# Two-layer decoder trunk on one core: the latent projection in blocks of 384, 384 and 288 columns, turned in three groups, with another home for its third weight tile

### What does this kernel compute?

```python
MLA_HEADS, MLA_NOPE, MLA_ROPE, MLA_V, MLA_Q_LORA, MLA_KV_LORA = 16, 64, 32, 64, 768, 256

def rms_norm(x, g):
    y = x * lax.rsqrt(jnp.mean(x * x, axis=-1, keepdims=True) + 1e-6)
    return y * g

def mla_mixer(h, pos, w_in, q_norm_g, kv_norm_g, w_q_up, w_kv_up, w_out):
    B, S, _ = h.shape
    H = MLA_HEADS
    dk = MLA_NOPE + MLA_ROPE
    q_lat, kv_lat, k_pe = jnp.split(h @ w_in, [MLA_Q_LORA, MLA_Q_LORA + MLA_KV_LORA], axis=-1)
    q = (rms_norm(q_lat, q_norm_g) @ w_q_up).reshape(B, S, H, dk)
    q = jnp.concatenate([q[..., :MLA_NOPE], rope(q[..., MLA_NOPE:], pos, MLA_ROPE)], axis=-1)
    kv = (rms_norm(kv_lat, kv_norm_g) @ w_kv_up).reshape(B, S, H, MLA_NOPE + MLA_V)
    k_pe = rope(k_pe[:, :, None, :], pos, MLA_ROPE)
    k = jnp.concatenate([kv[..., :MLA_NOPE], jnp.broadcast_to(k_pe, (B, S, H, MLA_ROPE))], axis=-1)
    v = kv[..., MLA_NOPE:]
    ...   # causal softmax attention by head, then @ w_out

def reference(...):
    h = x
    for i in range(2):
        u = rms_norm(h, ln_mix_pre[i])
        m = nsa_mixer(u, ...) if i == 0 else mla_mixer(u, ...)
        h = h + rms_norm(m, ln_mix_post[i])
        u = rms_norm(h, ln_ffn_pre[i])
        h = h + rms_norm(swiglu(u, ffn_w_gate[i], ffn_w_up[i], ffn_w_down[i]), ln_ffn_post[i])
    return h
```

### What was edited?

The 1056 columns are projected in three blocks of 384, 384 and 256 + 32 columns, each with two weight tiles (four chunks of 128 rows in each), in six tiles where there were five. The latents are turned in groups of 3, 3 and 2 chunks: the first amid the second block, the second amid the third, the third after half of the first query up projection. The third tile's halves get the space of `part_hi` and `part_lo`, and it is split ahead of the norm at the layer's border and not behind it. The splits of three later tiles, the roots and their inverses, the rotation of the first queries and of the key move to other places in the order of ScalarE and VectorE, and TensorE waits for `mla_out` ahead of the turning of the keys. Blank lines and most unchanged lines are left out of the diff.

```diff
+IN_BLOCK = 384
+IN_WIDTHS = (IN_BLOCK, IN_BLOCK, KVLAT + ROPE)
+LAT_CHUNKS = ((0, 3), (3, 6), (6, 8))
 SLOT = 2048
...
 MLA_IN = FFN0 + 3 * STEPS
-MLA_UP0 = MLA_IN + 5
+MLA_UP0 = MLA_IN + 6
 MLA_UP1 = MLA_UP0 + 3
...
                     return more_hi[n - first], more_lo[n - first]
-            if n in (NSA_OUT, MLA_OUT + 3):
+            if n in (NSA_OUT, MLA_IN + 2, MLA_OUT + 3):
                 return part_hi, part_lo
...
             return {FFN0: None, FFN0 + 1: None, FFN1: None, FFN1 + 1: None, FFN0 + 2: NSA_OUT + 2,
-                    FFN1 + 2: MLA_OUT + 1, MLA_IN: FFN0 + 2, MLA_IN + 1: FFN0 + 2, MLA_IN + 3: MLA_IN - 2,
+                    FFN1 + 2: MLA_OUT + 1, MLA_IN: FFN0 + 2, MLA_IN + 1: FFN0 + 2, MLA_IN + 2: FFN0, MLA_IN + 3: MLA_IN - 2,
                     MLA_IN + 4: MLA_IN - 1}.get(n, n - 2)
...
-        def lat_bank(t, b):
-            return bank[5 + t if b == 0 else (7, 0)[t]]
+        def block_bank(t, g):
+            return bank[((0, 1), (2, 3), (4, 7))[g][t]]
+        def lat_views(t, g, a):
+            c0, c1 = LAT_CHUNKS[g]
+            src = bank[((5, 6), (0, 1), (2, 3))[g][t]]
+            return a[:, c0:c1, t * P:(t + 1) * P], src[:, 0:(c1 - c0) * P].rearrange("p (c n) -> p c n", c=c1 - c0)
...
-            for b in range(2):
+            for b in range(3):
                 for half in range(2):
-                    load(MLA_IN + 2 * b + half, rows(mla_w_in, 4 * half, 4, block_cols(512 * b, 512)))
-            load(MLA_IN + 4, rows(mla_w_in, 0, KC, block_cols(D, ROPE)))
+                    load(MLA_IN + 2 * b + half,
+                         rows(mla_w_in, 4 * half, 4, block_cols(IN_BLOCK * b, IN_WIDTHS[b])))
...
-            def first_block(s, n, turned=0):
+            def first_block(s, n, turned=0, width=512):
...
                         (hi, lo), c, tok = home(n + k // 4), k % 4, slice(t * P, (t + 1) * P)
-                        last = product(pe, bank[t][:], act_hi[:, k, tok], act_lo[:, k, tok],
-                                       hi[:, c * 512:(c + 1) * 512], lo[:, c * 512:(c + 1) * 512],
-                                       k == 0, k == KC - 1)
+                        cols = slice(c * width, (c + 1) * width)
+                        last = product(pe, bank[t][:, 0:width], act_hi[:, k, tok], act_lo[:, k, tok],
+                                       hi[:, cols], lo[:, cols], k == 0, k == KC - 1)
                         if t == 1 and c == 3:
...
-            first_block(2, MLA_IN)
-            def turn_latents(t, b):
-                pe.wait_ge(sem("lat_ready"), 2 * b + t + 1)
-                for c in range(4):
-                    last = pe.transpose(lat_bank(t, b)[:, c * P:(c + 1) * P], lat[:, t, (4 * b + c) * P:(4 * b + c + 1) * P],
-                                        ident[:])
-                last.then_inc(sem("lat_turned"), 1)
-            def rotary_key(t):
-                return project(pe, MLA_IN + 4, [bank[4][:, a * ROPE:(a + 1) * ROPE] for a in range(T)], KC, ROPE, ts=[t],
-                               done=t == T - 1)
-            take(pe, MLA_IN + 2)
-            project(pe, MLA_IN + 2, [bank[2][:], bank[3][:]], 4, 512, 0)
-            for t in range(T):
-                turn_latents(t, 0)
-            take(pe, MLA_IN + 3)
-            project(pe, MLA_IN + 3, [bank[2][:], bank[3][:]], 4, 512, 4)
-            take(pe, MLA_IN + 4)
-            rotary_key(0)
-            for t in range(T):
-                turn_latents(t, 1)
-            rotary_key(1)
+            first_block(2, MLA_IN, width=IN_BLOCK)
+            def turn_latents(g):
+                for t in range(T):
+                    pe.wait_ge(sem("lat_ready"), T * g + t + 1)
+                    _, dst = lat_views(t, g, act_hi)
+                    c0, c1 = LAT_CHUNKS[g]
+                    for c in range(c0, c1):
+                        last = pe.transpose(dst[:, c - c0, :], lat[:, t, c * P:(c + 1) * P], ident[:])
+                    last.then_inc(sem("lat_turned"), 1)
+            for g in range(1, 3):
+                for half in range(2):
+                    n, width = MLA_IN + 2 * g + half, IN_WIDTHS[g]
+                    take(pe, n)
+                    project(pe, n, [block_bank(t, g)[:, 0:width] for t in range(T)], 4, width, 4 * half)
+                    if half == 0:
+                        turn_latents(g - 1)
             pe.wait_ge(sem("lat_lo"), 2 * T)
...
                 up_q(MLA_UP0, k)
+                if k == 2:
+                    turn_latents(2)
+            pe.wait_ge(sem("lat_lo"), 3 * T)
             for c in range(KVC):
...
             pe.wait_ge(sem("mla_kv_out"), 2 * T)
+            pe.wait_ge(sem("mla_out"), 1)
             for part in range(4):
...
                 if s == 1:
-                    split_hi(act, MLA_IN, SLOT)
+                    split_hi(act, MLA_IN, 4 * IN_BLOCK)
                 hidden_hi(STEPS - 1, last_hidT_hi)
...
-            split_hi(act, MLA_IN + 1, SLOT)
+            split_hi(act, MLA_IN + 1, 4 * IN_BLOCK)
+            split_hi(act, MLA_IN + 2, 4 * IN_BLOCK)
             boundary_act(chain, 1, FFN0 + 3 * STEPS - 1)
-            split_hi(act, MLA_IN + 2, SLOT)
-            split_hi(act, MLA_IN + 3, SLOT)
-            def lat_squares(k, t, src):
-                return act.activation(squares[:, 0:src.shape[1]], src, ACT.Square, scale=pre_scale(2, t),
-                                      accum_out=lstats[:, 3 * t + k:3 * t + k + 1])
-            def latents_hi(t, b):
-                act.wait_ge(sem("lat_turned"), 2 * b + t + 1)
-                copy(act_part(lat_hi, t, b), lat_bank(t, b)[:].rearrange("p (c n) -> p c n", c=4)) \
-                    .then_inc(sem("lat_hi"), 1)
+            split_hi(act, MLA_IN + 3, 4 * IN_BLOCK)
+            def lat_squares(g, t):
+                src = block_bank(t, g)[:, 0:IN_WIDTHS[g] if g < 2 else KVLAT]
+                act.activation(squares[:, 0:src.shape[1]], src, ACT.Square, scale=pre_scale(2, t),
+                               accum_out=lstats[:, 3 * t + g:3 * t + g + 1]).then_inc(sem("lat_squared"), 1)
+                act.wait_ge(sem("lat_squared"), T * g + t + 1)
+            def latents_hi(g):
+                for t in range(T):
+                    act.wait_ge(sem("lat_turned"), T * g + t + 1)
+                    dst, src = lat_views(t, g, lat_hi)
+                    copy(dst, src).then_inc(sem("lat_hi"), 1)
...
             for t in range(T):
-                lat_squares(0, t, bank[t][:]).then_inc(sem("lat_squared"), 1)
-                act.wait_ge(sem("lat_squared"), t + 1)
-            split_hi(act, MLA_IN + 4, KC * ROPE)
-            for t in range(T):
-                latents_hi(t, 0)
+                lat_squares(0, t)
+            split_hi(act, MLA_IN + 4, 4 * IN_WIDTHS[2])
+            latents_hi(0)
             wait_used(act, MLA_IN + 3)
             for t in range(T):
-                chain.link(lat_squares(1, t, bank[2 + t][:, 0:QLAT - 512]))
-                lat_squares(2, t, bank[2 + t][:, QLAT - 512:]).then_inc(sem("lat_squared"), 1)
-                act.wait_ge(sem("lat_squared"), T + t + 1)
+                lat_squares(1, t)
+            split_hi(act, MLA_IN + 5, 4 * IN_WIDTHS[2])
+            latents_hi(1)
             split_hi(act, MLA_UP0, 3 * QUAD * DK)
+            wait_used(act, MLA_IN + 5)
             for t in range(T):
-                latents_hi(t, 1)
+                scaled(lat[:, t, D:D + ROPE], block_bank(t, 2)[:, KVLAT:KVLAT + ROPE], pre_scale(2, t)) \
+                    .then_inc(sem("lat_out"), 1)
+                lat_squares(2, t)
             split_hi(act, MLA_UP0 + 1, 3 * QUAD * DK)
+            split_hi(act, MLA_UP0 + 2, KVC * 512)
+            latents_hi(2)
             for t in range(T):
...
                                bias=eps[:]).then_inc(sem("lat_roots"), 1)
-            wait_used(act, MLA_IN + 4)
-            for t in range(T):
-                scaled(lat[:, t, D:D + ROPE], bank[4][:, t * ROPE:(t + 1) * ROPE], pre_scale(2, t)) \
-                    .then_inc(sem("lat_out"), 1)
-            split_hi(act, MLA_UP0 + 2, KVC * 512)
             warm_exp(act)
-            act.wait_ge(sem("lat_inverted"), 2 * T)
             widths = (3 * QUAD * DK, 3 * QUAD * DK, KVC * 512)
             split_hi(act, MLA_UP1, widths[0])
+            act.wait_ge(sem("lat_inverted"), T)
             q_out("mla", 0, MLA_UP0 + 1)
             split_hi(act, MLA_UP1 + 1, widths[1])
+            act.wait_ge(sem("lat_inverted"), 2 * T)
             kv_out(0, MLA_UP0 + 2, (2, 3))
...
             split_hi(act, MLA_UP1 + 2, widths[2])
+            split_hi(act, MLA_UP1 + 3, widths[0])
             q_out("mla", 1, MLA_UP1 + 1)
...
-            split_hi(act, MLA_UP1 + 3, widths[0])
             attend("mla", 0, MLA_UP1 + 3, splits_0)
...
                 if s == 1:
-                    split_lo(dve, MLA_IN, SLOT)
+                    split_lo(dve, MLA_IN, 4 * IN_BLOCK)
                 hidden_lo(STEPS - 1, last_hidT_hi, last_hidT_lo)
...
```

(62 more changed lines are left out.)

### What does the profiler show before the change?

The page is one execution under the profiler, slowest core; times in us unless marked ns, Lnnn a source line. Parts: engine busy times, 40 slices in busy tenths (PEclk is TensorE's granted clock), DMA queues, the critical chain, the costliest instruction groups (busy, mean ns, idle before and its releaser), DMA issues.

```text
span 768.0 us, 9977 instructions
## 1 busy us (share of the span) xinstructions
PE 709.0 (92%) x3601; PEld 592.0 (77%) x3601; DVE 425.6 (55%) x887; ACT 387.5 (50%) x726; POOL 15.9 (2%) x39
## 2 busy tenths in 40 slices
PE   3999999899989999999997898998998999999995
PEld 2789877777868888888875697887776888888883
DVE  4567456577765444555456464535675554444554
ACT  6455365676653344443353456667636433334442
POOL 7000000000000000000000000000000000000000
PEclk9997999999999999999998979999899999999998
DMA  9662323113347544456551323343333555544421
GB/s 316 222 204 71 110 55 122 45 56 110 111 139 241 195 164 164 166 193 214 204 206 35 90 87 92 108 147 110 111 109 111 186 211 206 206 174 164 164 110 55
DMA packets 55921, 111.02 MB, mean 145 GB/s; under 512 B 4224, under 2 KB 15536, under 8 KB 55888
## 3 DMA queue, kind: packets, MB, share of 16 engines
q1 hardware_dynamic: 54544, 106.24, 41.3%
q0 software_dynamic: 1344, 4.35, 1.6%
HBM read 109.54 MB, written 1.05 MB: 144 GB/s over the span
## 4 chain that ended last, share of the span: by engine, by line
PE 78%; ACT 9%; DVE 8%; issue 3%; DMA 2%; SPq 0%; DVEq 0%; ACTq 0%
PE bank L283 23%; PE bank L284 22%; PE bank L285 22%; DVE w_lo L275 3%; ACT w_hi L267 3%; PE bank L842 2%; PE bank L862 2%; ACT s_sb L1324 1%; PE bank L759 1%; DMA raw<-in_nsa_w_in 1%; PE bank L909 1%; PE bank L872 1%; DMA raw<-in_mla_w_in 1%; PE bank L957 1%; PE bank L495 1%
## 5 line engine op out<-in xcount | busy, mean ns | idle before, releaser
L275 DVE TENSOR_TENSOR w_lo<-raw,w_hi 128x2048 fp32r<-128x2048 f32 (+6 forms) x112 | 209.4, 1886 | 83.8 <-ACT w_hi L267 83.6
L283 PE MATMUL bank<-w_hi,act_lo 128*128 128x512 f32 (+3 forms) x528 | 208.4, 395 | 13.9 <-DVE w_lo L275 9.5
L285 PE MATMUL bank<-w_hi,act_hi 128*128 128x512 f32 (+3 forms) x528 | 199.0, 377 | 0.0
L284 PE MATMUL bank<-w_lo,act_hi 128*128 128x512 f32 (+3 forms) x528 | 198.8, 377 | 0.0
L267 ACT ACTIVATE w_hi<-raw 128x2048 fp32r<-128x2048 f32 (+6 forms) x112 | 175.2, 1585 | 12.1 <-PE bank L285 10.3
L283 PEld LDWEIGHTS bank<-w_hi,act_lo 128*128 128x128 f32 x528 | 103.5, 196 | 35.5 <-issue 8.6
L284 PEld LDWEIGHTS bank<-w_lo,act_hi 128*128 128x128 f32 x528 | 103.7, 196 | 18.0 <-issue 1.9
L285 PEld LDWEIGHTS bank<-w_hi,act_hi 128*128 128x128 f32 x528 | 103.2, 195 | 17.9
L1268 ACT ACTIVATE hidT_hi<-bank 128x512 fp32r<-128x512 f32 x20 | 12.0, 598 | 168.1 <-PE bank L759 168.1
L1664 DVE TENSOR_TENSOR hidT_lo<-bank,hidT_hi 128x512 fp32r<-128x512 f32 x20 | 13.8, 692 | 134.2 <-ACT hidT_hi L1268 134.2
L284 PE MATMUL bank<-w_lo,hidT_hi 128*128 128x512 f32 x160 | 63.0, 394 | 0.0
(11 more groups left out here) (212 smaller groups left out, 904.1 us busy)
## 6 DMA issues: line engine op xcount, KB each, us to landing
raw<-in_w_gate_up SPq DMA_DIRECT2D x44, 1024.0 KB, 5.3
raw<-in_w_down SPq DMA_DIRECT2D x22, 1024.0 KB, 5.0
raw<-in_nsa_w_in SPq DMA_DIRECT2D x6, 1024.0 KB, 9.7
raw<-in_w_q_up SPq DMA_DIRECT2D x8, 576.0 KB, 4.3
raw<-in_nsa_w_out SPq DMA_DIRECT2D x4, 1024.0 KB, 5.0
raw<-in_mla_w_in SPq DMA_DIRECT2D x4, 1024.0 KB, 6.2
raw<-in_mla_w_out SPq DMA_DIRECT2D x4, 1024.0 KB, 5.4
gain<-in_gains POOLq DMA_DIRECT2D x7, 512.0 KB, 5.8
```

The lines of the kernel that those rows point to most:

```text
L275: ins = dve.tensor_tensor(lo[:, cols], raw[s][:, cols], hi[:, cols].bitcast(F32), ALU.subtract)
L283: pe.matmul(dst, a_lo, b_hi, start=start, stop=False)
L284: pe.matmul(dst, a_hi, b_lo, start=False, stop=False)
L285: return pe.matmul(dst, a_hi, b_hi, start=False, stop=stop)
```

### What were the times without the change?

| | |
|---|---|
| median of 3 runs | 769.05 us (767.82 to 769.4) |
| profiled execution | 769.73 us, its span 768.0 us |
| PE busy | 709.0 us (92%) |
| DVE busy | 425.6 us (55%) |
| ACT busy | 387.5 us (50%) |
| mean granted TensorE clock | 0.968 |
| chain that ended last | PE 78%, ACT 9%, DVE 8%, issue 3%, DMA 2% |

### What was predicted before the run?

TensorE was taken to bound the stretch from first latent matmul to first scores; 6.4 (passes) + 2.3 (wait) + 3 (clock) + 1 (later tile) − 3.5 (given back) gives 9.2 us saved: 759.8 us, range 756.8 to 763.5.

### What happened to the run time?

New time over old: 0.9862, so faster.

The changed kernel took 759.14 us (median of 4 runs, 757.71 to 763.1), the kernel before 769.22 us (4 runs, 767.82 to 772.12). The ratio is 0.9862 with a 95% interval of 0.9824 to 0.9901: faster by about 10.6 us (the two medians lie 10.1 us apart). The profiled execution took 757.71 us with a span of 756.0 us, 12.0 us less than the profiled span before.

What follows compares the result with a forecast made beforehand.

Steps and rivals of the forecast that it cites:

- counter-case: Ahead of the first keys: VectorE's reordered queue holds TensorE over 9 us, clock falls, about 771 us; slower given chance 0.03.
- Fewer and wider passes: Latent and rotary key projection: 7.9 us removed, 4.9 us saved by narrower passes, 6.4 us added; net 6.4 us gained.
- The removal of the narrow passes: Rotary key projection: the 48 passes of 32 columns go, transposes stay, about 7.9 us saved.
- The clock: Start of the latent and query matmul stretches: half clock behind the third tile's wait goes, about 3 us saved.
- The third tile: Second latent block: splitting this weight tile before the border ends a 2.33 us wait, for 0 to 0.5 us there.
- What is given back: Border and VectorE's queue: 0 to 0.5 us for the split, 2.5 us queue waits, 0.5 us small split waits.
- The later heads' tile: Next heads, at 479.08 us: earlier split of their fourth tile cuts a 1.78 us wait by about 1 us.

### Why was the prediction right, and in which step it was wrong?

**Main cause: the latent columns in three wide blocks in place of two of 512 and one of 32.** With the new blocks kept and both early splits undone (the third tile's ahead of the border, and the one of the later heads' tile), the kernel took 761.14 us against 770.38 for the kernel before (ratio 0.9868, 0.9836 to 0.9900); the whole change has 0.9862 (0.9824 to 0.9901). That kernel still has the new order of roots, inverses, rotations and other splits on ScalarE and VectorE, which was not undone by itself. But most of it acts between the first up projection and the first scores, and there the change takes 0.49 us more (17.71 us for 17.22), so the gain does not lie in it. The prediction said 759.8 us within 756.8 to 763.5, faster with a chance of 0.95, and 759.14 us was measured. It took its reason from TensorE being the limit from the first latent matmul to the first scores, and there the time went: 58.59 us before, 48.63 us after. Its counter-case, a VectorE queue that holds TensorE for over 9 us, did not come: the longest wait for it in that queue was 0.80 us.

**Fewer and wider passes: right in sum.** The prediction took 48 passes of 32 columns out, let 96 passes shrink from 512 to 384 columns, and put in 48 of 288 at 0.13 us: 6.4 us net with the rotary key's own clock loss. Between neighbours in a stream at full clock the trace after shows 0.13 us for 288 columns and 0.17 for 384; before it was 0.23 for 512 and 0.11 for 32. So a pass of 32 columns costs nearly as much as one of 288. The Trainium skill (TensorE: Matmul & The Clock Gate, Back-to-back issue gap) says that the spacing of matmuls is set by the matmul and its weight load together. By its rule for the load (the Trainium skill, TensorE: Matmul & The Clock Gate, LDWEIGHTS (loading the stationary operand)), columns over 1.2 in ns, an estimate for the 128 columns here is 107 ns. The 0.11 us of the 32-column passes at full clock agrees.

**The removal of the narrow passes was not a gain in itself.** The prediction counted 7.9 us of them as going, and the sum held only because wide passes came in their place. With 42 of the 48 left out of the kernel before, the stretch shrank from 9.20 to 6.40 us, waits of 1.74, 0.54 and 2.02 us for the latents stood in it, and the kernel took 769.36 us against 770.75, ratio 0.9979 (0.9953 to 1.0005). The last latents need about 6.4 us to be squared, multiplied, turned and split. The 48 narrow passes and their eight transposes would take about 6.0 us at full clock (an estimate: twice the 2.6 us of the first 24, and 0.79 us for eight transposes earlier in that trace), so what they cost beyond that time is mostly the clock. The change moves 256 of the 1024 latent columns behind the second block, so that this time is filled with wide passes, and that is how narrower first blocks become time won. Covering the turning by position is the smaller part: with the first two groups turned behind the third block, the up projection started 1.7 us later (2.4 us, counted from the second block), of 10.45 us won up to there.

**The clock: right in size, but this step had the wrong cause.** The prediction tied about 3 us of half clock, at the start of the second block and of the up projections, to the wait of 2.33 us for the third tile. In the kernel before with that tile split early the wait was gone and the second block took 11.94 us for 13.35. But the clock fell all the same where the rotary key is projected (0.58 from 443 to 452 us), and the up projections began at half clock as before, with 17.16 us up to the first scores for 17.22. So 1.4 us go with the wait, and the 2 us at the up projections (14 passes in 4.56 us, about 2.5 at full clock) go with the rotary key's stretch. Not even the 1.4 us are sure to go with it: in the kernel with 42 narrow passes left out the wait was 2.34 us and the second block ran at full clock, in 11.92 us.

What the runs show of the narrow stretch: in both traces with all 48 narrow passes the clock fell behind the first 24 of them, with no wait ahead. In the kernel before, these took 2.6 us at full clock and the other 24 took 5.1 us at half (0.69 from 443 to 452 us); the lower clock lasted into the up projections (0.79 in the next eleven microseconds, 1.00 after the change). With six of the 48 left, it fell too, behind the waits of 1.74 and 0.54 us for the latents (0.65 from 443 to 452 us). The five traces with the new blocks have 1.00 in the same microseconds. So TensorE went from 2.4 to 1.2 GHz behind narrow passes in two traces and behind waits in another; that the narrow passes alone brought it down is not shown, since no run gave that time wide passes in the old blocks. About 6 of the 11.94 us between the two traces are clock (an estimate from the kernel before: 1.4 us in the second block, 3.2 in the rotary key's stretch, 2.0 in the up projections, less 0.5 that the change loses more in its first block), and about 4 are passes.

The Trainium skill (TensorE: Matmul & The Clock Gate, What's actually happening) says that the point at which the clock changes varies from run to run for one kernel. No kernel was traced twice here, but two with the same instructions in the first block point the same way: the clock rose after 18 of its passes of 384 columns in the change, and after 13 with the turning moved.

**The third tile: this step failed.** The prediction credited its early split with the wait of 2.33 us and half clock behind it, less 0 to 0.5 us at the border. The wait went, but the price at the border is about as large. In the kernel before with that split alone moved, the border was 2.4 us longer (14.52 us from the last hidden block to the first latent matmul, 12.16 before), and the time 769.5 us against 770.75, ratio 0.9981 (0.9954 to 1.0008). In the change with the split put back, the border was 1.85 us shorter (11.03 us for 12.88) and the wait 2.08 us, at 756.6 us against 770.75, ratio 0.9817 (0.9765 to 0.9869): not slower than the change. The norm at the border starts on VectorE when the split ahead of it ends: at 405.30 us behind the moved split, which runs from 403.09 us for 2.29 us.

**What is given back: over-sized in the queue, under-sized at the border.** It foresaw 3 us of new waits: 2.5 us in VectorE's queue behind the first up projection, and 0.5 us at splits. The trace has 2.0 us: 0.80 us for the rotary key ahead of the turning of keys, 0.22 and 0.64 us at splits and 0.37 us in the first block; there was no wait for the rotated queries. The stage from the first up projection to the first scores came out 0.49 us longer, in spite of its full clock.

**The later heads' tile: under-sized.** 1 us was forecast, and the traces differ by 1.98 us between the first scores and the second heads' values. With that split alone put back, the wait of 1.77 us returned. In the whole time this is too small beside the spread: 762.11 us against 770.75, ratio 0.9866 (0.9823 to 0.9909).

**Luck in the sum.** That 759.8 us came within a microsecond of 759.14 is in part luck. The third tile's wait was counted as 1.8 to 2.3 us won and gave about nothing; against that, the new waits were 1 us less than forecast and the later heads' tile gave 1 us more.

### What carries over to other kernels?

Price a small remainder of a projection by its passes and not by its columns: 48 passes of 32 columns took 7.7 us, half of them at half clock (an estimate for all at full clock is 5.2 us), where 48 of 288 columns took 6.5 us. But look first at what the remainder covers: take it out alone, and if a chain of other engines' work stands behind it, the waits take its place, so wide passes must be moved there. A split moved ahead of a dependent chain is paid for in that chain when the engine has no slack there; compare both ends before counting the wait as won.

### What was not expected of the hardware?

The clock fell to half under a stream of 32-column passes with no wait ahead of it. In the kernel before with the third tile split early, 24 of them ran from 440.98 to 443.57 us at 0.11 us each, the other 24 ran from 445.02 us on at 0.21 us each, and the mean granted clock from 443 to 452 us was 0.58. And a wait of nearly equal length, on the same instruction, was followed by full clock in one execution and by half clock in another (the 1.78 us at the later heads' tile in the kernel before, and the 1.77 us with that split put back in the change: passes of 384 columns 0.17 and 0.32 us apart). An experiment that moves a wait of 2 us must therefore be read in the trace as well as in the time, since the clock behind it may be worth as much.
